# Gate products in four quadrants of the array with a half-swapped copy of u, and pooling moved from GpSimd to VectorE

**Profiler page.** One profiled execution on the slowest core, in us unless ns is written; L12 is line 12 of the kernel. 1 busy time (PEld: TensorE's weight loads), 2 busy tenths in 40 slices (PEclk: granted clock), 3 DMA queues, 4 the chain that ended last, 5 costly groups with the idle time before them and its releaser, 6 DMA issues.

```text
span 880.0 us, 12295 instructions
## 1 busy us (share of the span) xinstructions
PE 789.2 (90%) x3985; PEld 590.2 (67%) x3986; DVE 606.7 (69%) x701; ACT 439.6 (50%) x543; POOL 191.7 (22%) x192
## 2 busy tenths in 40 slices
PE   2899998999999899991899999999999999999970
PEld 1455353476768688781678878888788887888850
DVE  2240666998978845548788976588875799646865
ACT  3232167587694522233535746357463576425553
POOL 2008992000000000000302142221431226232120
PEclk9999999999999999995789999999999999999985
DMA  9955735100306354236687995879968799937776
GB/s 355 369 150 181 241 128 175 65 25 25 95 1 248 114 180 186 111 120 215 239 312 217 365 378 162 295 225 375 378 181 284 240 365 379 355 92 239 262 232 243
DMA packets 85180, 193.65 MB, mean 220 GB/s; under 512 B 10644, under 2 KB 23074, under 8 KB 85150
## 3 DMA queue, kind: packets, MB, share of 16 engines
q1 hardware_dynamic: 77730, 167.51, 52.8%
q0 software_dynamic: 7056, 25.15, 11.4%
q10 hardware_dynamic: 364, 0.60, 0.2%
HBM read 169.12 MB, written 24.66 MB: 220 GB/s over the span
## 4 chain that ended last, share of the span: by engine, by line
PE 61%; DMA 13%; DVE 10%; issue 6%; ACT 5%; SPq 2%; POOL 1%; DVEq 1%; POOLq 1%; ACTq 0%
PE bank L862 9%; PE bank L1154 6%; PE bank L1156 6%; PE bank L1155 6%; DMA mixed_rows<-ysc,idg 4%; PE bank L1044 3%; PE bank L907 3%; PE bank L1175 3%; PE bank L1045 3%; PE bank L1177 3%; PE bank L1176 3%; PE bank L1046 3%; DMA xg<-normed_rows,idg 3%; DMA mfirst<-in_mod_w 2%; PE bank L859 2%
## 5 line engine op out<-in xcount | busy, mean ns | idle before, releaser
L1852 DVE TENSOR_TENSOR gu<-raw_gu,gu 128x2048 fp32r<-128x2048 f32 x64 | 145.6, 2290 | 34.8 <-ACT gu L1483 34.7
L1154 PE MATMUL bank<-gu,xp 128*128 128x512 f32 x368 | 147.5, 401 | 3.7 <-issue 2.3
L1483 ACT ACTIVATE gu<-raw_gu 128x2048 fp32r<-128x2048 f32 x64 | 122.6, 1918 | 54.0 <-PE bank L1156 47.9
L1156 PE MATMUL bank<-gu,xp 128*128 128x512 f32 x368 | 145.3, 395 | 0.0
L1155 PE MATMUL bank<-gu,xp 128*128 128x512 f32 x368 | 144.8, 394 | 0.0
L862 PE MATMUL bank<-hT,wring 128*128 128x512 f32 x192 | 86.9, 600 | 0.0
L2014 DVE TENSOR_TENSOR dn<-raw_dn,dn 128x1024 fp32r<-128x1024 f32 x64 | 76.0, 1223 | 11.3 <-ACT dn L1519 9.1
L1154 PEld LDWEIGHTS bank<-gu,xp 128*128 128x128 f32 x368 | 70.3, 191 | 18.2 <-issue 2.5
L1156 PEld LDWEIGHTS bank<-gu,xp 128*128 128x128 f32 x368 | 70.0, 190 | 15.1
L1155 PEld LDWEIGHTS bank<-gu,xp 128*128 128x128 f32 x368 | 70.4, 191 | 14.0
L1175 PE MATMUL bank<-dn,hp 128*128 128x512 f32 x184 | 76.0, 413 | 4.0 <-DVE hp L2036 4.0
(11 more groups left out here) (342 smaller groups left out, 1467.6 us busy)
## 6 DMA issues: line engine op xcount, KB each, us to landing
raw_gu<-in_expert_w_gate SPq DMA_DIRECT2D x64, 512.0 KB, 6.1
raw_gu<-in_expert_w_up SPq DMA_DIRECT2D x64, 512.0 KB, 7.8
raw_dn<-in_expert_w_down SPq DMA_DIRECT2D x64, 512.0 KB, 9.9
mring<-in_mod_w SPq DMA_DIRECT2D x18, 1024.0 KB, 5.9
mfirst<-in_mod_w SPq DMA_DIRECT2D x6, 1024.0 KB, 18.8
wring<-in_w_in SPq DMA_DIRECT2D x12, 512.0 KB, 3.8
xt<-in_x SPq DMA_DIRECT2D x2, 2048.0 KB, 12.2
xr<-in_x SPq DMA_DIRECT2D x8, 512.0 KB, 3.7
```

What stands on the lines that cost most here:

```text
L1154: pe.matmul(bank[g][:], x_hi, w_hi, start=k == 0, stop=False)
L1156: mm = pe.matmul(bank[g][:], x_lo, w_hi, start=False, stop=k == KD - 1)
L1483: A_(gu[j][0][:], raw_gu[j][:], ACT.Copy).then_inc(s_hgu, 1)
L1852: tt(gu[j][1][:], raw_gu[j][:], gu[j][0][:].bitcast(F32), ALU.subtract).then_inc(s_logu[j], 1)
```

**Timings so far.**

- time, median of 3 runs: 879.22 us (877.52 to 879.39)
- the profiled execution: span: 880.0 us
- TensorE matmul busy: 789.2 us, 90% of the span
- VectorE busy: 606.7 us, 69%
- ScalarE busy: 439.6 us, 50%
- GpSimd busy: 191.7 us, 22%
- mean granted TensorE clock: 0.960
- gates, first to last matmul instruction: 115.7 to 250.5 us

**Computes.**

```python
def rglru_direction(u, wa, ba, wx, bx, lam, h0, reverse):     # called for both directions
    uh = u.reshape(B, N, REC_HEADS, REC_HEAD_DIM)              # 8 heads of 64
    r = sigmoid(einsum('bnhi,hij->bnhj', uh, wa) + ba)
    ig = sigmoid(einsum('bnhi,hij->bnhj', uh, wx) + bx)
    log_a = -LRU_C * r * softplus(-lam)
    a = exp(log_a)
    b = sqrt(-expm1(2.0 * log_a)) * (ig * u)
    a_cum, b_cum = associative_scan(_linear_combine, (a, b), axis=1, reverse=reverse)
    return b_cum + a_cum * h0[:, None, :]

def pool_branch(z_p, pool_w, pool_scale, rows):                # windows 2, 4, 8, 16 on a 16 x 64 grid
    ...
    d = stack([box_mean(box_mean(grid_g, w, axis=1), w, axis=2)], axis=2) - u
    y = einsum('bngi,gij->bngj', d, pool_w)
```

**Patch.** The block-diagonal matrix goes. `gw` holds, in its upper 64 partitions, the 64x64 matrices of gate a, in its lower 64 those of gate x, for both heads. GpSimd issues two DMA transfers for each tile that copy U with its halves swapped into `usw`. One token part of one direction is then four 64x64 products, into two banks, one for each gate; ScalarE evicts both before the next part. The gates have two pairs of banks, the z units a ring of three. Pooling is done by VectorE, ahead of the convolution of tile 0. The forward scan writes Q instead of RH[0], and the load of `gff` waits for the last gates.

```diff
@@ tiles
+        usw = at("usw", [P, TOT], F32, o + 12288)
-        bdg = at("bdg", [P, 4, NI, P], F32, o); o += 8192
+        gw = at("gw", [P, 2, NI, P], F32, o + 1024); o += 8192
@@ order of the gate units
-        GUNITS = [(i, d, g, q) for i in range(NI) for d in range(2) for g in (1, 0) for q in range(3)]
+        GUNITS = [(i, d, q) for i in range(NI) for d in range(2) for q in range(3)]
+        zbank = lambda u: bank[u if u < 4 else u % 3]
@@ loads
-                        sp.dma_start(bdg[64 * h:64 * h + 64, 2 * d + g, :, 64 * h:64 * h + 64],
+                        sp.dma_start(gw[64 * g:64 * g + 64, d, :, 64 * h:64 * h + 64],
...
-            sp.wait_ge(s_pd, 2)
+            spread_row(3)
+            sp.wait_ge(s_rm, 6)
+            sp.wait_ge(s_g, len(GUNITS))
             sp.dma_start(gff[:], everywhere(norm_ffn_g[0:1])).then_inc(s_scin, 16)
-            spread_row(3)
@@ GpSimd: the pooling (two rounds) goes, in its place
+            for i in range(NI):
+                pool.wait_ge(s_conv, i + 1)
+                for h in range(2):
+                    pool.dma_start(usw[64 * h:64 * h + 64, :], U[i % 2][64 - 64 * h:128 - 64 * h, :])\
+                        .then_inc(s_usw, 16)
@@ TensorE
-                        pe.wait_ge(s_zu, u - 3)
+                        pe.wait_ge(s_zu, u - 2)
...
-            def gates(i, d):
-                if d == 0:
-                    pe.wait_ge(s_conv, i + 1)
-                for g in (1, 0):
-                    for q, (a, w) in enumerate(GPARTS):
-                        n = GUNITS.index((i, d, g, q))
-                        if n >= 3:
-                            pe.wait_ge(s_gu, n - 2)
-                        pe.matmul(bank[4 + n % 3][:, 0:w], bdg[:, 2 * d + g, i, :], U[i % 2][:, a:a + w],
-                                  start=True, stop=True).then_inc(s_g, 1)
+            def gates(i, d, q):
+                a, w = GPARTS[q]
+                n = GUNITS.index((i, d, q))
+                if n % 6 == 0:
+                    pe.wait_ge(s_conv, i + 1)
+                    pe.wait_ge(s_usw, 32 * (i + 1))
+                if n >= 2:
+                    pe.wait_ge(s_gu, 2 * n - 2)
+                b_a, b_x = bank[3 + 2 * (n % 2)], bank[4 + 2 * (n % 2)]
+                lo, hi = slice(0, 64), slice(64, P)
+                pe.matmul(b_a[lo, 0:w], gw[lo, d, i, lo], U[i % 2][lo, a:a + w], start=True, stop=True)
+                pe.matmul(b_x[hi, 0:w], gw[hi, d, i, hi], U[i % 2][hi, a:a + w], start=True, stop=True)
+                pe.matmul(b_a[hi, 0:w], gw[lo, d, i, hi], usw[lo, a:a + w], start=True, stop=True)
+                pe.matmul(b_x[lo, 0:w], gw[hi, d, i, lo], usw[hi, a:a + w], start=True, stop=True).then_inc(s_g, 1)
...
-                gates(i, 0)
+                gates(i, 0, 0)
+                gates(i, 0, 1)
                 if i < NI - 1:
                     z_unit(2 * i + 4, "c")
                 else:
                     z_unit(10, 0, range(0, 4))
-                gates(i, 1)
-            z_unit(10, 0, range(4, KD))
+                gates(i, 0, 2)
+                gates(i, 1, 0)
+                gates(i, 1, 1)
+                if i == NI - 1:
+                    z_unit(10, 0, range(4, KD))
+                gates(i, 1, 2)
@@ ScalarE, rec_gates
-                    for g in (1, 0):
-                        ...
-                        for q, (a, w) in enumerate(GPARTS):
-                            n = GUNITS.index((i, d, g, q))
-                            act.wait_ge(s_g, n + 1)
-                            A_((RH, IH)[g][d][:, a:a + w], bank[4 + n % 3][:, 0:w], ACT.Tanh, scale=0.5,
+                    if i >= 1:
+                        act.wait_ge(s_y, 3 * i if d else 3 * i - 2)
+                    for q, (a, w) in enumerate(GPARTS):
+                        n = GUNITS.index((i, d, q))
+                        act.wait_ge(s_g, n + 1)
+                        for g in (1, 0):
+                            A_((RH, IH)[g][d][:, a:a + w], bank[3 + g + 2 * (n % 2)][:, 0:w], ACT.Tanh, scale=0.5,
                                bias=hb_[:, 2 * d + g, i:i + 1]).then_inc(s_gu, 1)
@@ VectorE, ahead of conv(0)
+            def pooled(m):
+                z = yT[:, :, 4 + m, :]
+                ...
+                dve.wait_ge(s_zu, UNIT[(("p", m), 1)] + 1)
+                ...
+                tt(z4, C0[:, :, 0:COLS].rearrange("p (t r) c -> p t r c", r=2), z4, ALU.subtract).then_inc(s_pd, 1)
+                dve.wait_ge(s_pd, m + 1)
+            for m in range(2):
+                pooled(m)
@@ VectorE, rec_scan
-                        dve.tensor_tensor_scan(RH[0][:], AA[0][:], IH[0][:], 0.0, ALU.mult, ALU.add).then_inc(s_y, 1)
+                        dve.tensor_tensor_scan(Q[:], AA[0][:], IH[0][:], 0.0, ALU.mult, ALU.add).then_inc(s_y, 1)
```

More of the change, by code:

```diff
@@ L331, in build @@
         s_zu = sem("z_taken")
+        s_usw = sem("u_halves_swapped")
         s_conv = sem("u_ready")
@@ L515, in _ @@
             sp.dma_start(ctxt[:], ctx[0].rearrange("(t p) d -> p t d", p=P)).then_inc(s_x[2], 16)
-            sp.wait_ge(s_z0, 4)
+            sp.wait_ge(s_z0, 3)
             for d in range(2):
@@ L660, in _ @@
             pool.memset(zpad[:], 0.0).then_inc(s_z0, 1)
-            pool.memset(bdg[:], 0.0).then_inc(s_z0, 1)
             pool.memset(wfb[:], 0.0).then_inc(s_z0, 1)
@@ L676, in link @@
                 pool.wait_ge(s_pc, chain[0])
[L678 to L714, removed]
@@ L843, in z_unit @@
                     if u >= 4:
-                        pe.wait_ge(s_zu, u - 3)
+                        pe.wait_ge(s_zu, u - 2)
                     if n >= R0:
                         pe.wait_ge(s_spl, SPLIT.index(("z", n)) + 1)
-                o_ = bank[u % 4][:, 0:CTX] if part == "c" else bank[u % 4][:]
+                o_ = zbank(u)[:, 0:CTX] if part == "c" else zbank(u)[:]
                 for k in steps:
@@ L931, in pool_products @@
                 pe.wait_ge(s_pd, 2)
-                pe.wait_ge(s_gu, len(GUNITS))
+                pe.wait_ge(s_gu, 2 * len(GUNITS))
                 for m in range(2):
@@ L959, in feature_product @@
                             a = (2 * i + g) * P
-                            mm = pe.matmul(bank[u % 4][:, a:a + P], zfold[m][:, g, j, i * P:(i + 1) * P],
+                            mm = pe.matmul(zbank(u)[:, a:a + P], zfold[m][:, g, j, i * P:(i + 1) * P],
                                            csw[m][:, g * P:(g + 1) * P], start=True, stop=True)
@@ L1261, in take_p @@
                 act.wait_ge(s_z, u + 1)
-                A_(yT[:, 4 * part:4 * part + 4, 4 + m, :], bank[u % 4][:].rearrange("p (t n) -> p t n", n=P),
+                A_(yT[:, 4 * part:4 * part + 4, 4 + m, :], zbank(u)[:].rearrange("p (t n) -> p t n", n=P),
                    ACT.Copy).then_inc(s_zu, 1)
@@ L1274, in take_x @@
                 if i == 0:
-                    act.wait_ge(s_z0, 4)
+                    act.wait_ge(s_z0, 3)
                 else:
@@ L1285, in take_x @@
                     uo = 0 if part == "c" else CTX + part * HALF
-                    A_(zpad[:, zo:zo + w], bank[u % 4][:, 0:w], ACT.Copy)
-                    A_(U[i % 2][:, uo:uo + w], bank[u % 4][:, 0:w], ACT.Identity, scale=V("convw", 2 * NI + i),
+                    A_(zpad[:, zo:zo + w], zbank(u)[:, 0:w], ACT.Copy)
+                    A_(U[i % 2][:, uo:uo + w], zbank(u)[:, 0:w], ACT.Identity, scale=V("convw", 2 * NI + i),
                        bias=V("convb", i)).then_inc(s_zu, 1)
@@ L1297, in take_g @@
                     act.wait_ge(s_z, u + 1)
-                    A_(gz[i % 2][:, part * HALF:(part + 1) * HALF], bank[u % 4][:], ACT.Copy)
-                    A_(gt[:, part * HALF:(part + 1) * HALF], bank[u % 4][:], ACT.Square).then_inc(s_zu, 1)
+                    A_(gz[i % 2][:, part * HALF:(part + 1) * HALF], zbank(u)[:], ACT.Copy)
+                    A_(gt[:, part * HALF:(part + 1) * HALF], zbank(u)[:], ACT.Square).then_inc(s_zu, 1)
             def gelu_tanh(i):
@@ L1307, in take_f @@
                 act.wait_ge(s_z, u + 1)
-                A_((zf0, zf1)[m][:, part * HALF:(part + 1) * HALF], bank[u % 4][:], ACT.Copy).then_inc(s_zu, 1)
+                A_((zf0, zf1)[m][:, part * HALF:(part + 1) * HALF], zbank(u)[:], ACT.Copy).then_inc(s_zu, 1)
             def rec_gates(i):
@@ L1314, in rec_gates @@
                 for d in range(2):
-                    for g in (1, 0):
[L1316 to L1322, removed]
-                        for q, (a, w) in enumerate(GPARTS):
-                            n = GUNITS.index((i, d, g, q))
-                            act.wait_ge(s_g, n + 1)
-                            A_((RH, IH)[g][d][:, a:a + w], bank[4 + n % 3][:, 0:w], ACT.Tanh, scale=0.5,
+                    if i >= 1:
[5 more added lines that the diff above has]
+                            A_((RH, IH)[g][d][:, a:a + w], bank[3 + g + 2 * (n % 2)][:, 0:w], ACT.Tanh, scale=0.5,
                                bias=hb_[:, 2 * d + g, i:i + 1]).then_inc(s_gu, 1)
```

(40 more changed lines are left out.)

**Estimate beforehand.** TensorE, with ScalarE close behind, paced the gate blocks; ScalarE would become the limit. Gains of 3 + 0 in tile 2 + 0.7 in tile 3, less rounding, about 3 us, gave 876.2 us, range 870.0 to 882.5.

**Outcome.** The kernel now needs 0.51% more time.

The changed kernel takes 883.43 us (median of 7 runs, 881.12 to 886.05), the kernel before 878.89 (7 runs): a ratio of 1.0051, 95% interval 1.0031 to 1.0072, so it is slower by half a per cent. The forecast was 876.2.

What follows compares the result with a forecast made beforehand.

Steps and rivals of the forecast that it cites:

- a gain of 3 us: Whole kernel: gains of 3 us, 0 in tile 2 and 0.7 in tile 3, less some rounding; later stages only shift.
- Four products at once: Gate blocks: four quadrants run side by side, so a block's products halve from about 8.6 to 4.3 us.
- ScalarE the limit: Gate blocks: with products halved, ScalarE's twelve evictions and its Exp and Tanh become the limit.
- 2.2 us earlier in every tile: Recurrent tiles: TensorE's gate work ends about 2.2 us earlier in each tile.
- Tile 0: First recurrent tile: gains about 4 us at the end of its decays, with the first convolution down from 18.45 to 5.34.
- tile 1: Second recurrent tile: gets only 3 of tile 0's about 4 us.
- VectorE's low halves came last: Tile 1: VectorE's low halves come last, so only 3 of about 4 us arrive.
- The copy itself: Between convolution and gates: swapping u's halves, 655 KB in two transfers, takes an estimated 5 us against 3.5 us slack.
- the loop of 34.4 us: Last Tanh of tile 2 to that of tile 3: 15.1 to convolution end, 5 copy, 14.3 gates, replacing 35.1.
- 0 and 0.7 us gained in tiles 2 and 3: Later recurrent tiles: tile 2 adds 0 and tile 3 adds 0.7 us to the 3 us gained before.
- The alternative that it named for a slower kernel: Recurrent tiles: copy of 8 us or more, or no row-half overlap, loses 2 to 3 us each; about 884; slower 0.24.
- Pooling: Before the first convolution: pooling moves into VectorE's 28.3 us of idleness; about 30 us of work there is off the path.

**Why the prediction was wrong.**

The forecast was a gain of 3 us, to 876.2; measured was a loss of 4.5, to 883.43, outside the range of 870.0 to 882.5.

**The main cause.** In the changed kernel the gates of a tile cannot begin before the half-swapped copy of u is there, 5.1 us behind the convolution, where the kernel before had 2.6 and 3.6 us to spare in tiles 2 and 3; and the waits that the change makes for TensorE halve its clock, which lengthens the projections that run beside the copy. From the gates of tile 1 to the last recurrent output the kernel takes 109.2 us instead of 102.7. Without the copy (the swapped products then read u itself, so heads are mixed) it takes 106.2, with the waits filled by products that nobody reads 107.7, with both edits 101.6. So copy and low clock together are worth 7.5 us, more than the 6.5 lost. They stand side by side, not in a row: with the waits filled alone the time of the whole kernel was 882.28 us against 883.43, because the gates of tiles 2 and 3 then waited 2.67 and 1.67 us for the copy instead of 1.05 and 0.66. Against the kernel before with the pooling alone moved to VectorE, whose gates are the old ones, the last recurrent output comes 4.5 us later and the median is 5.6 us longer.

**Four products at once: right.** Four 64x64 products start within 0.02 us of each other and the next four follow after 0.43 to 0.48 us. That this makes ScalarE the limit was right too: the sixth and last group of a block waits 2.89 us for it. The Trainium skill, "TensorEngine Tiling (Array Packing)", under PSUM Bottleneck, warns that tiling speeds up TensorE but not the emptying of PSUM; the trace agrees, with that wait. But TensorE's gate work does not end 2.2 us earlier in every tile. In the order of the tiles the blocks take 12.3, 15.9, 11.6 and 11.2 us instead of 13.4, 13.0, 13.0 and 12.9.

**Tile 0: nearly right; tile 1: half.** ScalarE's last Tanh of tile 0 ended 3.0 us earlier (about 4 forecast). In tile 1 it ended 1.6 us earlier, where 3 were forecast: VectorE's low halves came last, as said, and TensorE waited 3.16 us for them, but the context unit behind that wait ran at the lower clock and took 4.5 us instead of 3.0.

**The copy itself: right in size, wrong in place.** 5 us were estimated, from a load of another size; 5.1 passed from the end of the convolution to the first gate product. The forecast worked out its price once, in the loop of tile 3, and let tile 2 come out even. There the gates had begun 2.6 us behind the convolution, in the kernel before (its timeline, 194.94 + 5.34 to 202.90):

```profile
194.94 5.34 DVE L1703 SCALAR_TENSOR_TENSOR U<-zpad,pv,U 128x256 f32<-128x256 f32 x6
```

So the copy cost 2.5 us there, and the gates gave back 1.1.

**The step that failed: the loop of 34.4 us.** From the last Tanh of one tile to that of the next, 15.1 to the end of the convolution, 5 for the copy and 14.3 for the gates were to replace 35.1. From tile 2 to tile 3 it measured 16.4, 5.1 and 15.1, 36.7 in all; from tile 1 to tile 2 16.0, 5.1 and 15.4, 36.5. Two terms were too small. Lines of the changed kernel's timeline, from the last Tanh of tile 2 to that of tile 3:

```profile
217.72 1.44 ACT L1309 ACTIVATE RH<-RH,lamw 128x1280 f32<-128x1280 f32 x1
...
230.22 5.37 DVE L1716 SCALAR_TENSOR_TENSOR U<-zpad,pv,U 128x256 f32<-128x256 f32 x6 [1.26 <-ACT U L1268]
...
240.69 0.61 PE L881 MATMUL bank<-U,gw 64*64 64x512 f32 x1 [0.66 <-issue]
...
246.28 0.47 ACT L1302 ACTIVATE IH<-bank,hb__127 128x256 f32<-128x256 f32 x1 [0.68 <-PE bank L884]
...
254.39 1.44 ACT L1309 ACTIVATE RH<-RH,lamw 128x1280 f32<-128x1280 f32 x1
```

The convolution of tile 3 waited 1.26 us for a projection that ran in part at half the clock. And the gates took about 1 us longer than the 14.3 of the forecast, 0.7 of it since ScalarE waits for the third group of products, which stands behind the context unit. So instead of 0 and 0.7 us gained in tiles 2 and 3, 1.4 and 1.6 were lost, and the last Tanh of tile 3 ended at 255.8 us, against 254.4 in the kernel before.

**What the forecast left out.** It had no term for the clock: it let the projections between two gate blocks stay as they were, 22.5 us at the full clock, although with ScalarE as the limit TensorE has to wait inside the gate block; those of tiles 2 and 3 took 24.1 and 24.7. It did not ask what such waits would trigger. The alternative that it named for a slower kernel, a copy of 8 us or row halves that do not overlap, was not what happened; that its 884 us lies near the measured time is chance.

**Pooling: off the path, as forecast, but without a gain that the time shows.** Moved alone, it cut the first convolution from 18.45 to 5.36 us, and in its profile the gates of tile 1 begin at 164.7 us against 167.8 and 169.4 in the two of the kernel before. Yet the time was 877.88 us (ratio 0.999, 0.9969 to 1.0011). So the 3 us that the forecast counted for tile 1 were not seen in the time even where the gates were left alone.

**What stays open.** The profiles show the experts beginning 1.6 us later in one pair and 0.2 earlier in the other, the medians are 4.5 us apart. The 6.5 us lost are measured for the stretch that was profiled; how much of the 5 us won ahead of it the median run of the kernel before already had is not shown. That the whole kernel would be faster without copy and low clock is not shown either, as the kernel without the copy mixes the heads and its later stages are not compared.

**What to carry to other kernels.**

A copy between two engines' steps costs on a loop what its latency exceeds the slack by: compare the latency (5.1 us here) with the time between the producer's end and the consumer's start (2.6 and 3.6 us), for every tile and not for one. Where two ways end at the same wait, take both away before judging either: here 1.4 and 3.0 us apart, 7.5 together. And when TensorE is made faster than the engine that empties its banks, look for independent work to put into the waits, as this kernel does in its last tile, where the clock stayed at 1.00 from 240 to 260 us.

**What the runs showed of the hardware.**

- TensorE's clock fell to its lower level (products 0.42 us apart instead of 0.23) shortly after single waits of 3.16, 2.89 and 2.67 us between busy stretches. Behind waits of 1.67 and 1.05 us it did not, and behind the wait for ScalarE's copy of a row of the modulation it did in one profile of the kernel before (3.73 us) and not in the other (3.42 us).
- The same six VectorE instructions took 18.45 us while GpSimd worked and 5.36 us when it did not, with nothing else changed but the place of the pooling.
- A copy of two transfers of 320 KB within SBUF, issued by GpSimd, let its reader start 5.1 us after its source was complete (198.69 to 203.78 us); without the copy the reader started 1.1 us earlier and did not wait.
- Four 64x64 products in the four quadrants of the array started within 0.02 us of each other, and the next four 0.43 to 0.48 us later.
